# Second block's gate and pool projections: three of four pairs of tiles in seven products of sums instead of eight

## The edit

The units of zp for tiles 0 and 1 stay as they are, four units, now the first four. Tiles 2 and 3, 4 and 5, and 6 and 7 are three sets. In a set, the two output tiles by the two halves of the 1024 input features give four weight blocks, the two halves of the features by the two halves of the tokens four token blocks, and the 2x2 block product is formed from seven products of sums instead of eight. Each of the seven is a group of four calls of `pe.matmul` at 256 tokens, accumulated in one of banks 2 to 5 in turn.

What is new on each engine: four token deltas of 128x1024 on VectorE, once, after two of the eight restores; four weight sums of 128x512 a set on GpSimd, one of them written over its panel; a copy of a set's first product on ScalarE, straight into `zp`; seven additions of 128x256 a set on VectorE, also into `zp`; two Silu of 128x512 on ScalarE in place, for tiles 2 and 3. The twelve copies by ScalarE of the units that fall away are gone. The eight context-norm sums lie behind every second group, from the fourth group of the first set on, and go into bank 0 instead of 2, so the first of them waits for the last restore. The ring slots of the first four panels come free after units 0 to 3 and after each set's last group. Pooling of groups 0 and 1 waits for the second set, of 2 and 3 for the third.

```diff
-        self.slots = [ring.place((self.done, 8 + 2 * i + 1)) for i in range(4)]
+        self.slots = [ring.place((self.done, 3))] + [ring.place((self.formed, 7 * q + 6)) for q in range(self.QUADS)]
...
+    def differ(self, v):
+        t1, t2, t3, t4 = self.deltas
+        after(v, self.norm.shifted, KT - 1)
+        v.tensor_tensor(t1, self.tokens(0, 1), self.tokens(0, 0), ALU.subtract).then_inc(self.differed.sem, 1)
+        v.tensor_tensor(t3, self.tokens(1, 1), self.tokens(0, 1), ALU.subtract).then_inc(self.differed.sem, 1)
+        after(v, self.differed, 0)
+        v.tensor_tensor(t2, self.tokens(1, 1), t1, ALU.subtract).then_inc(self.differed.sem, 1)
+        after(v, self.differed, 2)
+        v.tensor_tensor(t4, self.tokens(1, 0), t2, ALU.subtract).then_inc(self.differed.sem, 1)
+
+    def sum_weights(self, g, q):
+        s1, s2, s4 = self.sums[q % 2]
+        if q >= 2:
+            after(g, self.formed, 7 * (q - 2) + 5)
+        self.slots[1 + q].landed(g)
+        g.tensor_tensor(s1, self.block(q, 1, 0), self.block(q, 1, 1), ALU.add).then_inc(self.summed.sem, 1)
+        after(g, self.summed, 4 * q)
+        g.tensor_tensor(s2, s1, self.block(q, 0, 0), ALU.subtract).then_inc(self.summed.sem, 1)
+        g.tensor_tensor(self.block(q, 1, 0), self.block(q, 0, 0), self.block(q, 1, 0), ALU.subtract).then_inc(self.summed.sem, 1)
+        after(g, self.summed, 4 * q + 1)
+        g.tensor_tensor(s4, self.block(q, 0, 1), s2, ALU.subtract).then_inc(self.summed.sem, 1)
+
+    def quad_products(self, pe, q, between):
+        t1, t2, t3, t4 = self.deltas
+        s1, s2, s4 = self.sums[q % 2]
+
+        def product(i, weights, tokens):
+            for c in range(4):
+                m = pe.matmul(self.quad_bank(q, i), weights[:, c * P:(c + 1) * P], tokens[:, c, :], start=(c == 0), stop=(c == 3))
+            m.then_inc(self.formed.sem, 1)
+            if i % 2:
+                between(3 * q + i // 2)
+
+        self.slots[1 + q].landed(pe)
+        if q:
+            after(pe, self.quad, 7 * q - 4)
+        product(0, self.block(q, 0, 0), self.tokens(0, 0))
+        if q:
+            after(pe, self.quad, 7 * q - 3)
+        else:
+            after(pe, self.differed, 2)
+        after(pe, self.summed, 4 * q + 1)
+        product(1, s2, t2)
...
+        product(2, self.block(q, 1, 0), t3)
...
+        product(3, s1, t1)
+        after(pe, self.first, q)
+        product(4, self.block(q, 0, 1), self.tokens(1, 0))
...
+        product(5, s4, self.tokens(1, 1))
...
+        product(6, self.block(q, 1, 1), t4)
...
+    def quad_adds(self, v, q):
+        (low0, high0), (low1, high1) = ([self.zp_half(q, i, s) for s in range(2)] for i in range(2))
+        after(v, self.first, q)
+        after(v, self.formed, 7 * q + 1)
+        v.tensor_tensor(high0, self.quad_bank(q, 1), low0, ALU.add).then_inc(self.quad.sem, 1)
...
+        after(v, self.formed, 7 * q + 6)
+        v.tensor_tensor(low1, self.quad_bank(q, 6), low1, ALU.add).then_inc(self.quad.sem, 1)
...
             @block.gpsimd
             def _(g):
                 pooled.zero(g)
+                for q in range(conv.QUADS):
+                    conv.sum_weights(g, q)
...
-                for n in range(8):
+                def ctx_sums(n):
+                    if n == 1:
+                        after(pe, norm.restored, KT - 1)
+                    if 1 <= n <= KT:
+                        ctx_norm.sum(pe, 0, n - 1)
+
+                for n in conv.whole[0:4]:
                     conv.unit(pe, n)
-                for n in range(8, 16):
-                    conv.unit(pe, n)
-                    ctx_norm.sum(pe, 0, n - 8)
+                for q in range(conv.QUADS):
+                    conv.quad_products(pe, q, ctx_sums)
                 for n in range(16, 18):
                     conv.unit(pe, n)
+                after(pe, conv.quad, 7 * conv.QUADS - 1)
                 gates.products(pe, ready)
...
-                for n in range(8):
+                for n in conv.whole[0:2]:
                     conv.keep(e, n)
                 e.wait_ge(ctx_in.sem, ctx_in.at(0))
-                for t in range(KT):
+                for t in range(4):
                     ctx_norm.square(e, 0, t)
-                    conv.keep(e, 8 + t)
+                for n in conv.whole[2:4]:
+                    conv.keep(e, n)
+                for q in range(2):
+                    conv.quad_first(e, q)
+                    for t in range(2 * q + 4, 2 * q + 6):
+                        ctx_norm.square(e, 0, t)
+                for i in range(2):
+                    conv.quad_silu(e, 0, i)
+                conv.quad_first(e, 2)
                 ctx_norm.root(e, 0)
...
-                for t in range(KT):
+                for t in range(2):
                     norm.restore(v, t)
+                conv.differ(v)
+                for t in range(2, KT):
+                    norm.restore(v, t)
+                for q in range(conv.QUADS):
+                    conv.quad_adds(v, q)
                 conv.zero_edges(v)
```

More of the change, by code:

```diff
@@ L3346, with __init__ @@
 class Convolved:
-    def __init__(self, k, ring, h, norm, ctx_norm, zp, lat, ctx, taps):
+    QUADS = 3
+    def __init__(self, k, ring, h, norm, ctx_norm, zp, lat, ctx, taps, deltas, sums):
+        self.deltas, self.sums = deltas, sums
         self.k, self.h, self.norm, self.ctx_norm, self.zp, self.lat, self.ctx, self.taps = k, h, norm, ctx_norm, zp, lat, ctx, taps
@@ L3355, in __init__ @@
         n = len(self.units)
-        self.done = Turns(k.flag("projected"), n)
-        self.kept = Turns(k.flag("projection_copied_act"), 16)
+        self.whole = [u for u, (kind, t, _) in enumerate(self.units) if kind != "zp" or t < 2]
+        self.nth = {u: m for m, u in enumerate(self.whole)}
+        self.done = Turns(k.flag("projected"), len(self.whole))
+        self.kept = Turns(k.flag("projection_copied_act"), 4)
+        self.differed = Turns(k.flag("token_deltas"), 4)
+        self.summed = Turns(k.flag("weight_sums"), 4 * self.QUADS)
+        self.formed = Turns(k.flag("quad_product"), 7 * self.QUADS)
+        self.first = Turns(k.flag("quad_first"), self.QUADS)
+        self.quad = Turns(k.flag("quad_steps"), 7 * self.QUADS)
         self.tapped = Turns(k.flag("projection_copied_dve"), 3 * (n - 16))
@@ L3360, in __init__ @@
         self.silued = Turns(k.flag("gated_silu"), n - 16)
-        self.slots = [ring.place((self.done, 8 + 2 * i + 1)) for i in range(4)]
-        self.slots += [ring.place((self.done, self.index[("lat", 2 * i + 1, None)])) for i in range(6)]
+        self.slots = [ring.place((self.done, 3))] + [ring.place((self.formed, 7 * q + 6)) for q in range(self.QUADS)]
+        self.slots += [ring.place((self.done, self.nth[self.index[("lat", 2 * i + 1, None)]])) for i in range(6)]
     def fetch(self, sp, i, zp, qkv):
@@ L3371, in unit @@
         kind, i, s = self.units[n]
[L3372 to L3376, removed]
+        m = self.nth[n]
+        if 2 <= m < 6:
+            pe.wait_ge(self.kept.sem, self.kept.at(m - 2))
+        elif m >= 6:
+            pe.wait_ge(self.tapped.sem, self.tapped.at(3 * (m - 6) + 2))
         slot = self.slots[i // 2 if kind == "zp" else 4 + i // 2]
@@ L3392, in keep, with tokens, block @@
         lo, hi = SPANS[s]
-        a.wait_ge(self.done.sem, self.done.at(n))
-        a.activation(self.zp[:, t, lo:hi], self.bank(n)[:, 0:HALF], ACT.Silu if t < 4 else ACT.Copy).then_inc(self.kept.sem, 1)
+        after(a, self.done, self.nth[n])
+        a.activation(self.zp[:, t, lo:hi], self.bank(n)[:, 0:HALF], ACT.Silu).then_inc(self.kept.sem, 1)
+    def tokens(self, i, j):
+        return self.h[:, 4 * i:4 * i + 4, j * HALF:(j + 1) * HALF]
+    def block(self, q, i, j):
+        at = (i * KT + 4 * j) * P
+        return self.slots[1 + q].buf[:, at:at + 4 * P]
@@ new lines, in quad_bank @@
+    def quad_bank(self, q, i):
+        return self.k.bank[:, 2 + (7 * q + i) % 4, 0:HALF]
+    def differ(self, v):
[7 more added lines that the diff above has]
+        v.tensor_tensor(t4, self.tokens(1, 0), t2, ALU.subtract).then_inc(self.differed.sem, 1)
@@ new lines, in quad_products @@
+    def quad_products(self, pe, q, between):
[17 more added lines that the diff above has]
+        product(1, s2, t2)
+        if q:
+            after(pe, self.quad, 7 * q - 2)
+        after(pe, self.summed, 4 * q + 2)
+        product(2, self.block(q, 1, 0), t3)
+        if q:
+            after(pe, self.quad, 7 * q - 1)
+        product(3, s1, t1)
+        after(pe, self.first, q)
+        product(4, self.block(q, 0, 1), self.tokens(1, 0))
+        after(pe, self.summed, 4 * q + 3)
+        after(pe, self.quad, 7 * q)
+        product(5, s4, self.tokens(1, 1))
+        if q == 0:
+            after(pe, self.differed, 3)
+        after(pe, self.quad, 7 * q + 1)
+        product(6, self.block(q, 1, 1), t4)
@@ L3396, in out, with quad_silu @@
+    def quad_silu(self, a, q, i):
+        after(a, self.quad, 7 * q + 6)
```

(16 more changed lines are left out.)

18 lines of the change are left out of this document (17 added, 1 removed).

## What the kernel has to compute

```python
hl = modulate(rms_norm(xl, norm_mix[i]), sh1_l, sc1_l)
hc = modulate(rms_norm(xc, norm_mix[i]), sh1_c, sc1_c)

def even_project(h, w_in, conv_w, a_log, dt_bias):
    proj = h @ w_in
    qkv, z, gates, pool_in = jnp.split(proj, [QKV_W, QKV_W + V_W, QKV_W + V_W + 4 * DN_HEADS], axis=-1)
    qkv = jax.nn.silu(dw_conv(qkv, conv_w)).astype(jnp.float32)
    ...

def even_output(o, z, pool_in, ...):
    o = rms_norm(o, o_norm) * jax.nn.silu(zh)
    groups = jnp.stack([centred_mean(pg, n_seg, seg_len, w) - pg
                        for pg, w in zip(jnp.split(pool_in, len(POOL_WINDOWS), axis=-1), POOL_WINDOWS)], axis=2)
    ...
```

## Where the time went without the edit

| | |
|---|---|
| median of 3 runs | 2819.39 us (2818.64 to 2819.72) |
| the profiled execution | 2819.84 us |
| its span | 2818.0 us |
| TensorE busy | 2744.8 us, 97% |
| VectorE, ScalarE, GpSimd busy | 1136.6, 519.8, 536.2 us |
| TensorE's products of this class, L3387 | 576 records, 173.3 us |

### One profiled run, no edit

How to read it: one execution, slowest core, us unless ns; L and a number is a source line. 1 busy time by engine, 2 the same in 40 slices (tenths; PEclk the granted TensorE clock), 3 DMA queues, 4 the chain that set the end, 5 groups by cost and what they waited for, 6 DMA issues and landing times. The chain is left out here.

```text
span 2818.0 us, 36275 instructions
## 1 busy us (share of the span) xinstructions
PE 2744.8 (97%) x15260; PEld 1785.2 (63%) x15260; DVE 1136.6 (40%) x2212; ACT 519.8 (18%) x1154; POOL 536.2 (19%) x371
## 2 busy tenths in 40 slices
PE   8999999999999999999999999999989999998998
PEld 5444477777886445888887745788833337873333
DVE  2325533444412233444442274666232235643223
ACT  1424420000001232111000231434011011011011
POOL 1000003233341010244442210011010004431000
PEclk9999999999999999999999999999999999999999
DMA  8211025775222221222121400210289982229994
GB/s 265 94 42 55 30 90 217 270 271 194 83 97 86 90 82 36 89 90 90 64 86 49 169 16 16 85 33 10 120 345 420 421 338 75 90 104 366 421 421 200
DMA packets 70042, 431.13 MB, mean 153 GB/s; under 512 B 8202, under 2 KB 9017, under 8 KB 25720
## 3 DMA queue, kind: packets, MB, share of 16 engines
q1 hardware_dynamic: 65080, 412.48, 38.2%
q0 software_dynamic: 4800, 16.33, 1.7%
HBM read 422.33 MB, written 13.79 MB: 155 GB/s over the span
## 5 line engine op out<-in xcount | busy, mean ns | idle before, releaser
L467 PE MATMUL bank<-h,weight_ring 128*128 128x256 f32 x912 | 218.8, 383 | 1.1 <-DVE arena L391 1.0
L467 PEld LDWEIGHTS bank<-h,weight_ring 128*128 128x128 f32 x912 | 170.6, 190 | 36.9 <-issue 13.3
L1287 PE MATMUL bank<-h,weight_ring 128*128 128x512 f32 (+2 forms) x464 | 179.7, 539 | 0.6 <-DVE h L273 0.6
L3387 PE MATMUL bank<-h,weight_slots 128*128 128x256 f32 (+1 forms) x576 | 173.3, 455 | 0.8 <-ACT h L2529 0.8
L622 PE MATMUL bank<-arena,weight_ring 128*128 128x256 f32 x704 | 155.0, 379 | 0.0
L3387 PEld LDWEIGHTS bank<-h,weight_slots 128*128 128x128 f32 x576 | 107.3, 190 | 64.7 <-issue 47.2
L622 PEld LDWEIGHTS bank<-arena,weight_ring 128*128 128x128 f32 x704 | 133.7, 190 | 18.6 <-issue 0.4
L2862 PE MATMUL bank<-weight_slots,tokens_T 128*64 128x512 f32 x592 | 141.6, 593 | 2.1 <-issue 2.1
L467 PE MATMUL bank<-h,arena 128*128 128x256 f32 x608 | 143.6, 379 | 0.0
L1287 PEld LDWEIGHTS bank<-h,weight_ring 128*128 128x128 f32 (+1 forms) x464 | 84.8, 188 | 89.4 <-issue 86.0
L467 PEld LDWEIGHTS bank<-h,arena 128*128 128x128 f32 x608 | 115.5, 190 | 15.7
(11 more groups left out here) (552 smaller groups left out, 4517.6 us busy)
## 6 DMA issues: line engine op xcount, KB each, us to landing
arena<-in_ada_w SPq DMA_DIRECT2D x48, 1024.0 KB, 5.0
weight_ring<-in_gu SPq DMA_DIRECT2D x44, 1024.0 KB, 5.0
weight_slots<-in_w_up SPq DMA_DIRECT2D x42, 1024.0 KB, 26.2
weight_slots<-in_w_down SPq DMA_DIRECT2D x34, 1024.0 KB, 21.9
weight_slots<-in_w_gate SPq DMA_DIRECT2D x32, 1024.0 KB, 23.3
weight_ring<-in_w_gate SPq DMA_DIRECT2D x32, 1024.0 KB, 23.3
weight_ring<-in_w_down SPq DMA_DIRECT2D x30, 1024.0 KB, 23.8
weight_ring<-in_down SPq DMA_DIRECT2D x32, 704.0 KB, 4.1
```

The source lines that it names most:

```text
L467: m = pe.matmul(self.bank(q, i), weights[:, c * P:(c + 1) * P], tokens[:, c, :], start=(c == 0), stop=(c == 3))
L1287: m = pe.matmul(out, lhs, rhs, start=(c == 0), stop=(c == last - 1))
L3387: m = pe.matmul(self.bank(n)[:, 0:hi - lo], slot.buf[:, at:at + P], self.h[:, c, lo:hi], start=(c == 0), stop=(c == KT - 1))
```

## On the chip

About level: a run takes 0.23% less time than it did.

| | before | after |
|---|---|---|
| median of 14 runs each | 2819.55 us (2818.39 to 2822.89) | 2812.93 us (2811.53 to 2818.54) |
| ratio, 95% interval | | 0.9977 (0.997 to 0.9984) |
| profiled execution, its span | 2819.84, 2818.0 us | 2813.07, 2811.3 us |

The forecast was 2814.2 us, no change by the bound of 0.2%, and a range from 2812.9 to 2816.6. The median lies 6.6 us under before. By itself that is a little past the 0.2% (5.64 us), where the text put 15% of the chance, and it is inside the range by 0.03 us. The interval of the ratio holds 0.998, however, so by that bound the measurement doesn't tell the change from none, as forecast.

What follows compares the result with a forecast made beforehand. The prediction took the stage to be bound by TensorE's own work; 5.18 us fewer products, all else at nothing, gave 2814.66 us, or 2814.2 us as median, range 2812.9 to 2816.6 us.

Steps and rivals of the forecast that it cites:

- The sum: Whole kernel: 5.18 us saved on TensorE, all else at nothing, taking the profiled 2819.84 us to 2814.66, median 2814.2 us.
- The pace of the groups: In the three sets on TensorE: seven groups of four products take 12.09 us a set, as in the later short-convolution mixer.
- The deltas and the weight sums: Before the sets: VectorE's token deltas take 7.2 us, GpSimd's weight sums come in time; each costs TensorE nothing.
- The cover of 6 us: First set: the third token delta is ready at 1563.9 us, some 6 us before TensorE's second group needs it.
- Behind the stage: After the sets: panels no later, context norm chain gains 1.2 us on 3.7 us slack, pooling covered; the 5.18 us last.
- how the numbers follow: Whole kernel: chances of faster 0.15, same 0.80, slower 0.05, and the range built with 1 us of scatter either way.
- Handover: In the sets: each of 21 groups pays a turn; at 0.6 us each, +7.4 us, 2826.8 us; chance 0.05.
- Deltas late: First set: VectorE and GpSimd take turns, so the second group waits 1.4 us: 2815.6 us; chance 0.05.
- Given back: Downstream: a wait fixed in time, such as for experts' weight panels, returns the saving: 2819.4 us; chance 0.04.
- More than forecast: After the stage: freed slots and an earlier context norm remove small waits, some 0.8 us more: 2813.4 us; chance 0.07.

Runs made afterwards that it cites:

- the kernels with one and two: The changed kernel with one set or two sets of seven groups instead of three, the other tiles as plain units: 2817.35 us and 2815.13 us.
- the late deltas: The changed kernel with token deltas behind all eight restores and two, four or six unread subtractions: 2813.24, 2819.0 and 2820.99 us.

## Looking back

### Why the prediction was right and where it was not

**The sum.** Right: 12 products of 0.432 us, 5.18 us, against 5.17 in the profiles, and 1.72 to 1.73 for each set in the kernels with one and two.

**The pace of the groups.** Right. The later mixer's 12.09 us came again three times, although ScalarE's queue and the context sums were new.

**The deltas and the weight sums.** Cost right, nothing; their time a little short (7.9 us against 7.2, since the fourth met GpSimd too and took 2.17 and not 1.22 us). The cover of 6 us is confirmed from both sides by the late deltas. By the rule of the Trainium skill, "SBUF — State Buffer", section "SBUF: two separate sides", subtractions with both operands in SBUF wait for GpSimd's instruction, and the norm's outputs and restores, with one operand in PSUM, do not. The trace agrees: 2.3 us against 1.21 for a subtraction, and 5.36 us for the outputs with GpSimd's sums beside them as without.

**Behind the stage.** Right that nothing took the gain back: 148.07 us from the wide units to the recurrence in every profile. The context norm's slack rose to 4.3 us. I had let it gain more: the outputs took 10.44 and not 9.45 us. All eight now run beside pooling, at 1.4 to 1.5 us each but one; before, the last came behind pooling's end and took 0.47 us, and the first began between two of its instructions.

**The step that missed is the last: how the numbers follow.** I gave the runs a scatter of 1 us either way from three runs of before that lay 1.1 us apart. Over 14 runs they lie 4.5 us apart, and the changed kernel's 7.0. The start of the stage lay between 1551.46 and 1553.70 us in the profiles, with the landing of x as one part of it (the first product at 8.43 to 10.01), and a fall of the clock in a thin place costs 0.7 us at the recurrence and 1 to 2 us around 2560 us: the stretch of some 60 us there is 61.1 to 61.7 with it and 59.6 to 60.2 without. Nothing in the sum was of the size of these. So the 80% for no change were too sure for a forecast only 0.5 us from the bound: the first median fell past 0.2%, the second on it (0.998), and no change holds only as both intervals reach across the bound. That the range held 2812.93 us is luck. Its lower end was set by small waits that would vanish later on, which did not happen, and it held by 0.03 us; it should have reached 1 us further down.

**The rivals.** Handover: out, at 0.00 us a group. Deltas late: out by 6.5 us. Its price, 1.4 us for a wait of 1.4, was near what a wait of 1.2 us cost here, 1.47 us with the clock at 1.00 behind it; the wait of 3.9 us cost 5.8 us, with the clock at 0.68 behind it. Given back: out. More than forecast: this is what was measured, but not for the reason given; TensorE's waits on others behind the stage are the same. The largest, in the waits from 1762 us to the end in the profile of after, has the numbers of the earlier trace rows:

```profile
PE bank L114 <- DVE left L2987: 4.9, 14, 0.4
```

### What to carry to other kernels

Where TensorE is busy without a gap, the gain of fewer products is their number times the pace of the neighbours, if a row shows the same scheme at full pace elsewhere in the kernel; then look for the slack of each new operand, not for its cost. Before forecasting a change of 0.2%, find the scatter of single executions in the trace: the first landing, and each thin place, where the clock may fall. Compare stretches between two landmarks in the profiles rather than spans: here they told 0.01 us where medians told 1 us. And when medians of few runs are compared, see first whether the runs had the same mean clock.

### What the runs showed of the hardware

A wait of 1.2 us on TensorE cost 1.5 us, and one of 3.9 us cost 5.8, as the granted clock fell behind it. The Trainium skill, "TensorE: Matmul & The Clock Gate", section "HAM oscillation — how this bites in real kernels", says that a long enough wait between two runs of matmuls makes the second start at the low clock; the trace agrees for 3.9 us (0.68 over 5.3 us). It also falls without such a wait: around the start of the recurrence TensorE was busy for 8.7 of 10 us in an execution that kept the clock, and in another execution of the same program it fell there to 0.83 over 10 us, for 0.7 us. Of the twelve profiles of this study, the two first ones among them, five show a fall there.
